# Queries and forget gates of the recurrence as seven products of halves, with the sums on GpSimd

**Trace summary.** The page is one execution under the profiler, slowest core; times in us unless marked ns, Lnnn a source line. Parts: engine busy times, 40 slices in busy tenths (PEclk is TensorE's granted clock), DMA queues, the critical chain, the costliest instruction groups (busy, mean ns, idle before and its releaser), DMA issues. The chain is left out here.

```text
span 1817.1 us, 23095 instructions
## 1 busy us (share of the span) xinstructions
PE 1708.8 (94%) x8522; PEld 974.9 (54%) x8522; DVE 815.5 (45%) x2082; ACT 438.1 (24%) x1063; POOL 113.7 (6%) x141
## 2 busy tenths in 40 slices
PE   6999999999999999999999888889899899999987
PEld 3666565577667888756333232323368455644432
DVE  6566764525666555463222121222555363333324
ACT  3323223215552000014011010101222351322221
POOL 1100000000101000000000000000100000011100
PEclk9999999999999999999999999999999899999999
DMA  9856462901111422489999999999512225899995
GB/s 365 323 189 250 173 250 100 324 13 45 66 57 68 170 88 93 164 332 348 421 427 427 426 425 427 426 428 426 226 47 77 93 109 227 321 418 424 425 426 205
DMA packets 64509, 465.50 MB, mean 256 GB/s; under 512 B 10343, under 2 KB 11687, under 8 KB 43024
## 3 DMA queue, kind: packets, MB, share of 16 engines
q1 hardware_dynamic: 51456, 395.62, 54.0%
q0 software_dynamic: 11792, 64.28, 9.1%
q10 hardware_dynamic: 1152, 4.19, 0.6%
HBM read 455.44 MB, written 25.59 MB: 265 GB/s over the span
## 5 line engine op out<-in xcount | busy, mean ns | idle before, releaser
L2498 PE MATMUL moe_ps<-moe_up,moe_hg 128*64 128x512 f32 x1520 | 356.7, 595 | 44.0 <-DMA moe_up<-in_exp_gate 20.8
L2498 PEld LDWEIGHTS moe_ps<-moe_up,moe_hg 128*64 128x64 f32 x1520 | 109.7, 137 | 243.3 <-issue 185.8
L2537 PE MATMUL moe_ps<-moe_down,moe_midT 128*64 128x512 f32 x720 | 161.1, 596 | 3.9 <-DVE moe_midT L2652 3.9
L571 PE MATMUL mx_pair<-hT,hg_w 128*128 128x512 f32 x336 | 149.0, 596 | 0.0
L2677 DVE TENSOR_TENSOR x<-x,moe_ps 128x512 f32<-128x512 f32 (+1 forms) x112 | 62.0, 554 | 180.2 <-PE moe_ps L2469 180.2
L2623 ACT ACTIVATE moe_sig<-moe_ps 128x512 f32<-128x512 f32 (+1 forms) x32 | 15.7, 491 | 505.2 <-PE moe_ps L2498 505.1
L2662 DVE SCALAR_TENSOR_TENSOR moe_res<-moe_ps,moe_route_slot_share,moe_gain 128x512 f32<-128x512 f32 x64 | 45.1, 746 | 157.8 <-PE moe_ps L2537 157.8
L571 PEld LDWEIGHTS mx_pair<-hT,hg_w 128*128 128x128 f32 x336 | 62.1, 190 | 72.4 <-issue 71.5
L2537 PEld LDWEIGHTS moe_ps<-moe_down,moe_midT 128*64 128x64 f32 x720 | 49.0, 137 | 94.8 <-issue 87.6
L220 DVE CUSTOM_DVE_ANT_0 rest_w<-rest_w,onT 128x1024 f32<-128x1024 f32 x80 | 92.6, 1218 | 10.0 <-DMA rest_w<-in_mod_late 10.0
L2469 PE MATMUL moe_ps<-moe_res,moe_pair_placed 128*64 128x512 f32 (+1 forms) x448 | 92.8, 489 | 0.0
(11 more groups left out here) (507 smaller groups left out, 2655.6 us busy)
## 6 DMA issues: line engine op xcount, KB each, us to landing
moe_down<-in_exp_down SPq DMA_DIRECT2D x44, 2048.0 KB, 36.5
moe_up<-in_exp_up SPq DMA_DIRECT2D x31, 2048.0 KB, 40.0
moe_up<-in_exp_gate SPq DMA_DIRECT2D x31, 2048.0 KB, 36.1
moe_up<-in_exp_in SPq DMA_DIRECT2D x31, 2048.0 KB, 24.0
rest_w<-in_mod_second POOLq DMA_DIRECT2D x7, 2560.0 KB, 14.8
hg_w<-in_w_hg SPq DMA_DIRECT2D x32, 512.0 KB, 6.6
rest_w<-in_mod_rest POOLq DMA_DIRECT2D x8, 2048.0 KB, 8.4
xn<-in_w_merge SPq DMA_DIRECT2D x32, 512.0 KB, 4.5
```

What stands on the lines that cost most here:

```text
L571: last = pe.matmul(proj[bank][:, :], w[s][:, kc, :], k.hT[:, kc, :], start=(kc == 0), stop=(kc == KC - 1))
L2498: last = pe.matmul(self.up_ps[u][e * SLOTS:(e + 1) * SLOTS, :], self.hg[m % 2][:, kc, e * SLOTS:(e + 1) * SLOTS], part, start=(kc == 0), s ...
L2537: last = pe.matmul(self.res_ps[side][e * SLOTS:(e + 1) * SLOTS, :], self.midT[:, f, e * SLOTS:(e + 1) * SLOTS], w[:, e, side * 512:(side + ...
```

**Timings so far.**

| | PE | weight loads | DVE | ACT | POOL |
|---|---|---|---|---|---|
| whole span, busy us | 1708.8 (94%) | 974.9 (54%) | 815.5 (45%) | 438.1 (24%) | 113.7 (6%) |
| 172 to 204 us, one loop turn, busy us of 32.00 | 32.00 | 20.15 | 21.35 | 10.33 | 2.39 |
| 46 to 54 us, start of head 1, busy us of 8.00 | 8.00 | 7.56 | 3.24 | 5.70 | 1.99 |

**Task.**

```python
h = _layer_norm(x) * (1 + sc1[:, None]) + sh1[:, None]
proj = h @ w_in[l] + b_in[l]
(hq, hf, hi, hg, ...) = jnp.split(proj, split_idx, axis=-1)
o_h = _hgrn2(hq..., hf..., hi..., lb_all[l])     # 8 heads of width 128
...
def _hgrn2(q, f_raw, v, lb):                     # chunks of 32 tokens
    f = lb + (1 - lb) * jax.nn.sigmoid(f_raw)
    log_f = jnp.log(f)
    k = 1 - f
    ...
    b = jnp.cumsum(lfc, axis=3)                  # inside a chunk
    b_last = b[:, :, :, -1:, :]
    q_in = qc * jnp.exp(b)
    k_in = kc * jnp.exp(-b)
    k_end = kc * jnp.exp(b_last - b)
    att = where(causal, einsum('nbhid,nbhjd->nbhij', q_in, k_in), 0)
    o_intra = einsum('nbhij,nbhje->nbhie', att, vc)
    upd = einsum('nbhcd,nbhce->nbhde', k_end, vc)
    # S_0 = 0; per chunk: o_inter = q_in @ S, then S = exp(b_last) * S + upd
    return o_intra + o_inter
```

**Change tried.** For heads 1 to 7, q and f are made together by seven products of halves instead of eight (Winograd's form of Strassen's scheme). The q and f weight slices are the two rows of a 2x2 matrix of halves (contraction halves are the columns), the activations are split by contraction half and by token half. Each product is four matmuls of 256 tokens; four PSUM banks hold them, two of which are banks of the chunk updates. GpSimd makes four sums of tokens once (1024 elements per partition each) and four sums of weights for each head (512 elements each); ScalarE copies the first product out; VectorE makes five sums of 256 elements for each head, inside `rest.multiply`: three behind its first four products, two ahead of its last two. The f slice of the next head is now sent only when both q and f are used up, and GpSimd's order for the first heads is: token sums, weight sums of head 1, the product of keys, more sums, and then the spreading of the bias.

```diff
-    def multiply(self, dve, batch):
+    def multiply(self, dve, batch, behind_first=None, ahead_of_last=None):
         first = isinstance(batch, int) and batch == 0
         dve.wait_ge(self.loaded, batch * 16 + 16)
         for s in range(self.FIRST):
             self.product(dve, s, 0, self.sums[:, s:s + 1])
         if not first:
+            behind_first()
             dve.wait_ge(self.second_loaded, batch * 16)
             for s in range(self.FIRST, self.FIRST + self.SECOND):
+                if s == self.FIRST + self.SECOND - 2:
+                    ahead_of_last()
                 self.product(dve, s, 1, self.sums[:, s:s + 1])
         dve.drain().then_inc(self.used, 1)
         dve.tensor_copy(self.k.mod_raw[:, bass.ds(batch * 4, 4)], self.sums[:, 0:self.FIRST])
@@ -354,6 +357,7 @@
         pool.tensor_tensor(rest.acts[:, 0, :], rest.acts[:, 0, :], self.sig[:, 0, :], ALU.mult).then_inc(self.acts_ready, 1)
         pool.wait_ge(self.bias_kept, 2)
         pool.dma_start(k.bias_rows, self.r_sb).then_inc(self.stored, 16)
+        behind_bias()
         pool.wait_ge(self.sig_ready, 2)
         rest.load(pool, 0)
         pool.tensor_tensor(rest.acts[:, 1, :], rest.acts[:, 1, :], self.sig[:, 1, :], ALU.mult).then_inc(self.acts_ready, 1)
@@ -517,6 +521,11 @@
         q, sigf, fg, key, logf, b, left, eb, enb, eleft = row[0:10]
         k_tok, v_tok, att, junk = (r.rearrange("p (c e) -> p c e", e=P) for r in row[10:14])
         state = area[:, 14 * SEQ:14 * SEQ + N_CHUNK * P].rearrange("p (n e) -> p n e", e=P)
+        token_sums = area[:, 14 * SEQ + N_CHUNK * P:].rearrange("p (n k t) -> p n k t", n=3, t=256)
+        tokens = QuarterSums(k.hT, rest.free[:, 6:8, :].rearrange("p k (a t) -> p (k a) t", t=256), token_sums)
+        weights = WeightHalves(w[0:2], k.sb(ctx, "hg_w_sums", [P, 3, 4, P]))
+        u2, f_low, f_high = (rest.free[:, 4 + at // 2, at % 2 * 256:(at % 2 + 1) * 256] for at in (0, 2, 3))
+        f_sum = rest.free[:, 5, :]
         q_in = k.sb(ctx, "hg_q_in", [P, SEQ])
         k_in = k.sb(ctx, "hg_k_in", [P, SEQ])
         k_end = k.sb(ctx, "hg_k_end", [P, SEQ])
@@ -527,11 +536,14 @@
         tr_out, = k.banks(ctx, "hg_tr_out", 1)
         score, = k.banks(ctx, "hg_score", 1)
         opening = Opening(k, ctx, rest, gate, area, upd, [tr_out, score])
+        q_low_ps, p6_ps, f_low_ps, q_high_ps = (bank[:, 0:256] for bank in (upd[0], upd[1], proj[0], proj[1]))
 
         names = ("used_q used_f used_g used_v "
                  "q_kept f_kept g_kept v_kept fg_ready key_ready logf_ready b_ready left_ready eb_ready enb_ready eleft_ready "
                  "qin_ready kin_ready kend_ready keys_turned ktok_kept scores_done att_ready "
-                 "updates_done chain_done outputs_done raw_kept keys_projected").split()
@@ -542,7 +554,9 @@
                 opening.sync(sp, first_slices)
                 with sp.Fori(1, HEADS) as n:
                     for s, a in enumerate(slices):
-                        sp.wait_ge(S["used_" + a], n)
+                        if a == "f":
+                            sp.wait_ge(S["used_f"], 1)
+                        sp.wait_ge(S["used_" + ("q" if a == "f" else a)], n)
                         sp.dma_start(w[s], w_hg[n, s]).then_inc(S["loaded_" + a], 16)
                 key_slices.send(sp)
                 for s in range(2):
@@ -565,29 +579,51 @@
 
                 opening.tensor(pe, first_qfg)
 
-                def feature_major(s, a, bank, n):
-                    pe.wait_ge(S["loaded_" + a], n * 16 + 16)
-                    for kc in range(KC):
-                        last = pe.matmul(proj[bank][:, :], w[s][:, kc, :], k.hT[:, kc, :],
-                                         start=(kc == 0), stop=(kc == KC - 1))
-                    last.then_inc(S["used_" + a], 1)
+                def product(out, a, b, first):
+                    for kc in range(4):
+                        last = pe.matmul(out, a[:, kc, :], b[:, kc, :], start=(first and kc == 0), stop=(kc == 3), skip_group_check=True)
+                    return last
 
                 def project_qf(n, first):
 
+                    pe.wait_ge(S["loaded_q"], n * 16 + 16)
+                    pe.wait_ge(S["q_kept"], n)
+                    product(q_low_ps, weights.a11, tokens.b11, True)
+                    if first:
+                        pe.wait_ge(S["token_sum2"], 1)
+                    pe.wait_ge(S["weight_sum2"], n)
+                    product(p6_ps, weights.s2, tokens.t2, True).then_inc(S["p6_done"], 1)
+                    if first:
+                        pe.wait_ge(S["token_sum3"], 1)
+                    pe.wait_ge(S["weight_sum3"], n)
                     pe.wait_ge(S["g_kept"], n)
-                    pe.wait_ge(S["q_kept"], n)
-                    feature_major(0, "q", 0, n)
+                    product(f_low_ps, weights.s3, tokens.t3, True).then_inc(S["p7_done"], 1)
+                    pe.wait_ge(S["v_kept"], n)
+                    product(q_high_ps, weights.s1, tokens.t1, True).then_inc(S["p5_done"], 1)
                     turn_keys(n - 1, first)
-                    pe.wait_ge(S["v_kept"], n)
-                    feature_major(1, "f", 1, n)
+                    pe.wait_ge(S["u2_copied"], n)
+                    product(q_low_ps, weights.a12, tokens.b21, False).then_inc(S["q_low_done"], 1)
+                    if first:
+                        pe.wait_ge(S["token_sum4"], 1)
+                    pe.wait_ge(S["u3_ready"], n)
+                    product(f_low_ps, weights.a22, tokens.t4, False).then_inc(S["f_done"], 1)
+                    pe.wait_ge(S["weight_sum4"], n)
+                    pe.wait_ge(S["f_high_ready"], n)
+                    product(q_high_ps, weights.s4, tokens.b22, False).then_inc(S["used_q"], 1)
 
                 def project_gv(n):
                     pe.wait_ge(S["q_kept"], n + 1)
-                    feature_major(2, "g", 0, n)
+                    pe.wait_ge(S["f_low_ready"], n)
+                    pe.wait_ge(S["loaded_g"], n * 16 + 16)
+                    for kc in range(KC):
+                        last = pe.matmul(proj[0][:, :], w[2][:, kc, :], k.hT[:, kc, :], start=(kc == 0), stop=(kc == KC - 1))
+                    last.then_inc(S["used_g"], 1)
+                    pe.wait_ge(S["q_high_ready"], n)
                     project_v(n)
 
                 def project_v(n):
-                    pe.wait_ge(S["f_kept"], n + 1)
+                    if isinstance(n, int) and n == 0:
+                        pe.wait_ge(S["f_kept"], 1)
                     pe.wait_ge(S["loaded_v"], n * 16 + 16)
                     for c in range(TC):
                         for kc in range(KC):
@@ -637,11 +673,13 @@
 
                 project_v(0)
                 project_qf(1, True)
+                pe.wait_ge(S["q_kept"], 2)
                 scores_and_updates(0, True)
                 project_gv(1)
                 outputs(0)
                 with pe.Fori(1, HEADS - 1) as n:
                     project_qf(n + 1, False)
+                    pe.wait_ge(S["q_kept"], n + 2)
                     scores_and_updates(n, False)
                     project_gv(n + 1)
                     outputs(n)
@@ -665,6 +703,25 @@
                         act.wait_ge(S["qin_ready"], n)
                     act.activation(q, proj[0][:, :], ACT.Identity, bias=k.col("b_in", 0, 8)[:, bass.ds(n, 1)]).then_inc(S["q_kept"], 1)
 
+                def copy_first(n, first):
+
+                    act.wait_ge(S["p6_done"], n)
+                    if first:
+                        act.wait_ge(opening.stored, 16)
+                    else:
+                        act.wait_ge(S["q_high_ready"], n - 1)
+                    act.activation(u2, q_low_ps, ACT.Copy).then_inc(S["u2_copied"], 1)
+
+                def keep_q_low(n):
+                    act.wait_ge(S["q_low_done"], n)
+                    act.wait_ge(S["qin_ready"], n)
+                    act.activation(q[:, 0:256], q_low_ps, ACT.Identity, bias=k.col("b_in", 0, 8)[:, bass.ds(n, 1)]).then_inc(S["q_kept"], 1)
+
+                def keep_f_sum(n):
+                    act.wait_ge(S["f_high_ready"], n)
+                    act.wait_ge(S["f_low_ready"], n)
+                    act.activation(sigf, f_sum, ACT.Sigmoid, bias=k.col("b_in", 8, 8)[:, bass.ds(n, 1)]).then_inc(S["f_kept"], 1)
+
                 def keep_f(n):
                     act.wait_ge(S["used_f"], n + 1)
                     act.activation(sigf, proj[1][:, :], ACT.Sigmoid, bias=k.col("b_in", 8, 8)[:, bass.ds(n, 1)]).then_inc(S["f_kept"], 1)
@@ -705,14 +762,19 @@
                 keep_gate(0, tr_out)
                 log_decay(0)
                 decays(0, True)
-                with act.Fori(0, HEADS - 1) as n:
-                    keep_q(n + 1, False)
+                def head(n, first):
+                    copy_first(n + 1, first)
                     keep_keys(n)
-                    keep_f(n + 1)
+                    keep_q_low(n + 1)
+                    keep_f_sum(n + 1)
```

(98 more changed lines are left out.)

**Predicted.** The prediction took TensorE as the bound: 12 us saved over seven heads, minus 4.7 us for head 1, about 7 us less, giving 1812.8 us, between 1808 and 1818.5.

**Outcome.** Run time went up by 1.3%.

The changed kernel takes 1843.7 us (median of 4 runs, 1842.31 to 1847.66) against 1819.89 us before: a ratio of 1.0127, 95% interval 1.0115 to 1.0139. It is slower by 23.8 us. The profiled execution's span is 1842.6 us against 1817.1 us.

The account below looks back on a forecast made before the run.

Parts of the forecast that it names:

- The bound and the gain: Loop over heads: TensorE is busy for all of a 32.00 us turn; seven heads each save about 1.7 us, 12 us in all.
- GpSimd's four weight sums follow the loads by a wide margin before the next products: Steady loop turn: GpSimd's four weight sums, 1.27 us each, were expected to stay off the path.
- in the sum: Forecast total over the seven heads: 12 us saved minus 4.7 us for head 1, about 7 us less.
- Head 1's stall: Head 1, before the third product: slices land near 53.5 us, GpSimd works 7.5 us in series, TensorE stalls 4 to 5 us.
- The way to the other side that was named: Every turn: VectorE's sums come late, TensorE waits 2 to 3 us a head, about 1825 us; chance of slower 0.08.

**Why the prediction was wrong.**

The main cause of the slowdown is a drain on GpSimd. Between the first and the second of its weight sums GpSimd drains, and the drain does not end before the modulation weights that GpSimd has just begun to load have landed: 12.1 to 12.6 us in the loop, 8.9 us before head 2. With the two drains replaced by semaphores and nothing else changed the kernel took 1821.6 us instead of 1843.7; with the drains kept and the loads issued behind the sums it took 1825.3 us. What keeps even these two from a gain is above all head 1, 11 us longer than before.

- **The bound and the gain: right.** The prediction took TensorE as the bound and seven products of halves as 1.7 us less for each head. Without the drains one turn of the loop over heads, from v projection to v projection, is 30.82 us against 32.47 before, with TensorE busy throughout: 1.65 us less.
- **"GpSimd's four weight sums follow the loads by a wide margin before the next products": the step that failed.** The prediction had no term for the drain that stands in the diff between them. Only the first sum came early; the other three and the keys' product came some 12.5 us later, at the next head's first products. In four of the five turns of heads 3 to 7 TensorE then waited 0.78 us for the second sum, about 0.64 us for the keys' product and 0.68 us for a VectorE sum, which was late because VectorE's modulation products ran beside GpSimd's sums (three at 2.3 us instead of 1.2). The turn became 33.64 us instead of 30.8: 14 us over five heads, the gain of 1.7 us turned into a loss of 1.2.
- **Head 2 was not in the sum.** GpSimd came to the next loads 12.6 us later than before (the second was issued at 74.07 us instead of 61.50), behind the sums of head 1 and the spreading of the bias; it landed 28 us after issue, and the drain held the sum until 102.6 us. TensorE waited 6.25 us, and its next product ran at a granted clock of 0.50. The turn rose from 32.47 to 39.55 us; without the drains it was 31.59 us.
- **Head 1's stall: mechanism right, size too small.** The prediction put it at 4 to 5 us: the slices of q and f land as TensorE becomes free, and GpSimd then works 7.5 us in series before the third product. In the profiled run that product began 10 us later than it could have. The f slice, head 1's weights of the forget gate, took 10.2 us to land instead of 8.1 to 8.5, so GpSimd began 2.5 us after TensorE was free, and its series took 10.8 us, as its operations ran beside VectorE's products (1.7 to 2.2 us instead of 1.27, 3.3 instead of 2.36). The lower clock was not in the sum: the third and fourth products, at 0.50 wholly or mostly, took some 2.6 us more. So the turn grew by 10.9 us although the products save 1.7. With the drains replaced and VectorE's four products there left out (four columns of the modulation are then missing), GpSimd's series took 7.4 us, as forecast, and the turn was 38.15 us, 3.5 us less than with the drains replaced alone. With head 1 projected whole, as before, its turn was 30.48 us again.
- **The way to the other side that was named**, VectorE's sums late because GpSimd slows it, happened, but behind the drain; its 1825 us held neither the wait before head 2 nor the larger stall of head 1.

With head 1 whole and semaphores for the drains the kernel took 1815.6 us. Its head 2 still needed 34.28 us: the change sends the next q and f slices only once both of the head before are used, the f slice then took 17.5 us to land, and GpSimd's sums began with it, as TensorE began its products. That the later sending makes this is read from the trace; no run sent them earlier.

The Trainium skill, "SBUF — State Buffer", section "Who interferes with whom", says that a VectorE instruction with two SBUF inputs contends with a GpSimd instruction that reads SBUF. The trace agrees: VectorE's product of two SBUF operands went from 1.22 to 2.28 us and GpSimd's product of 512 elements from 1.27 to 2.25 us where they met.

**What to carry to other kernels.**

On GpSimd, order two dependent operations by a semaphore of the first, not by a drain, when the same engine has loads in flight: here that difference was 22 us. When work moves to an engine, look at everything that this engine has under way at that point and at what its neighbour runs at the same moment, not only at its idle share. A sum that gates a full engine's first use costs more than its wait if that engine's clock falls meanwhile: in head 1 waits of 7.8 us were followed by products some 4.4 us longer, an estimate from their durations in the trace.

**What the runs showed of the hardware.**

- GpSimd's drain waits for GpSimd's own loads to land: the gap between the two sums around it was 12.1 to 12.6 us with two loads just issued (in the turn shown the later of them landed 0.2 us before the next sum began), 8.9 us when they had been issued earlier, 0.5 us in head 1 with none in flight, and 0.3 us in the loop when the loads stood behind the sums. With a semaphore in its place and the loads just as new there was no such gap. Two short gaps, 0.8 us with the loads behind the sums and 1.3 us with head 1 whole, both before head 2, had no load of GpSimd in flight; what they waited for is not shown.
- In a wait of 4.9 us of TensorE in head 1, after it had been busy, the granted clock fell to 0.50, the lower level of 1.2 GHz, and stayed there until 70.5 us; in the wait of 6.25 us before head 2 it fell likewise. Eight records of 256 columns then took 3.75 us instead of 1.89.
- A VectorE operation on one SBUF tensor with per-partition scalars (the forget gate of head 0) took 4.24 us instead of 0.55 while two GpSimd operations ran back to back, and ended 0.3 us after the second of them. By the Trainium skill, "SBUF — State Buffer", section "Who interferes with whom", a VectorE instruction in a two-port mode and a GpSimd instruction lock each other out for a whole instruction. The trace agrees in that VectorE ended only behind GpSimd; that the gate ran in such a mode no run here shows.
